# The gated delta rule of one layer: two chunks of 128 tokens instead of four of 64

## The diff under test

The delta rule runs in 2 chunks of 128 tokens. The inverse of a 128x128 block is formed from its two 64x64 halves after the sixth level (`d_z`, `d_to`). The first chunk starts from no state, so only one state per head is made, and it is copied by ScalarE. The products of keys with keys and queries give whole 128x128 tiles, and the decays come from cumulative sums turned into rows. `some(steps, n)` and `scale_dve` are called in other places; their totals are the same.

```diff
--- before.py
+++ after.py
...
-        d_kg, d_ke, d_vt = S(4, 16, 128), S(5, 16, 128), S(6, 16, 128)
-        d_dt, d_pm = (flat(wP[:, i:i + 8, :]).rearrange("p (a b) -> p a b", b=64) for i in (0, 8))
-        d_gm, d_qk, d_at = S(8, 16, 64), S(8, 16, 64), S(7, 16, 64)
+        d_kt, d_vt = S(5, 16, 128), S(6, 16, 128)
+        d_dt, d_at, d_qk, d_iv = wP, S(7, 16, 128), S(8, 16, 128), S(2, 16, 128)
         d_tm, d_tt = S(1, 16, 64), S(1, 32, 64)[:, 16:32, :]
-        d_iv = S(2, 16, 128)
-        d_kc, d_st, d_vn = S(7, 16, 128), S(1, 8, 128), S(4, 8, 128)
+        d_pm, d_z = S(4, 16, 64), S(4, 32, 64)[:, 16:32, :]
+        d_kc, d_st = S(7, 8, 128), S(1, 8, 128)
+        d_vn = [S(4, 16, 128)[:, 8 * m:8 * m + 8, :] for m in range(2)]
...
+            def sums_by_row(i):
+                p = fill_bank(e, ("d_de", i), ("d_df", i))
+                e.wait_ge(*on("d_eg"))
+                for j, g, h, m in tiles(i):
+                    t = tr(e, p[:, j * 128:j * 128 + 128], d_gc[:, m * 8 + h:m * 8 + h + 1].broadcast_to([128, 128]))
                 t.then_inc(*P.up("d_de", i))
...
-            def products(i):
-                p = fill_bank(e, ("d_kk", i), ("d_at", i))
-                p2 = fill_bank(e, ("d_kq", i), ("d_qk", i))
-                for j, g, h, m in blocks(i):
-                    for y, o in ((d_k, p), (d_q, p2)):
-                        for c in (0, 64):
-                            a = m * 128 + c
-                            t = mm(e, o[c:c + 64, j * 64:j * 64 + 64], d_k[:, h, a:a + 64], y[:, h, a:a + 64], True, True)
-                t.then_inc(*P.up("d_kq", i))
+            def products(h):
+                p = fill_bank(e, ("d_kq", h), ("d_qk", h))
+                for m in range(2):
+                    a = h * 256 + m * 128
+                    t = mm(e, p[:, m * 256:m * 256 + 256].rearrange("p (x n) -> p x n", x=2), d_k[:, h, m * 128:m * 128 + 128],
+                           slab[:, 0:2, a:a + 128], True, True)
+                t.then_inc(*P.up("d_kq", h))
...
             sums()
-            for i in range(2):
-                differences(i)
             unit_pe(3)
+            sums_by_row(0)
+            sums_by_row(1)
             ada_sum_pe(e, 8)
             unit_pe(4)
+            sums_by_row(2)
+            sums_by_row(3)
             ada_turn_pe(e, 8)
...
-            products(0)
-            products(1)
-            for i in range(4):
+            for h in range(8):
+                products(h)
+            for i in range(2):
                 decays(i)
...
-                    if lv < 5:
-                        p = fill_bank(e, ("d_u", lv, i), ("d_tm", lv, i))
+                    p = fill_bank(e, ("d_u", lv, i), ("d_tm", lv, i))
...
-                    if lv < 5:
-                        for j, g, h, m in blocks(i):
-                            for c in (0, 64):
-                                t = mm(e, p[c:c + 64, j * 64:j * 64 + 64], d_tt[c:c + 64, g, :], d_pm[c:c + 64, g, :], True,
-                                       True)
-                        t.then_inc(*P.up("d_u", lv, i))
+                    for j, g, h, m in blocks(i):
+                        for c in (0, 64)[0:2 if lv < 5 else 1]:
+                            t = mm(e, p[c:c + 64, j * 64:j * 64 + 64], d_tt[c:c + 64, g, :], d_pm[c:c + 64, g, :], True, True)
+                    t.then_inc(*P.up("d_u", lv, i))
                     for j, g, h, m in blocks(i):
                         for c in (0, 64):
                             t = mm(e, p2[c:c + 64, j * 64:j * 64 + 64], d_pm[c:c + 64, g, :], d_tt[c:c + 64, g, :], True,
...
-            for i in range(4):
+            for i in range(2):
+                p = fill_bank(e, ("d_z", i), ("d_zc", i))
+                e.wait_ge(*on("d_tm", 5, i))
+                for j, g, h, m in blocks(i):
+                    t = mm(e, p[64:128, j * 64:j * 64 + 64], d_at[0:64, g, 64:128], d_tm[0:64, g, :], True, True)
+                t.then_inc(*P.up("d_z", i))
+            for i in range(2):
+                p = fill_bank(e, ("d_to", i), ("d_toc", i))
+                e.wait_ge(*on("d_zc", i))
+                e.wait_ge(*on("d_tt", 5, i))
+                for j, g, h, m in blocks(i):
+                    t = mm(e, p[0:64, j * 64:j * 64 + 64], d_z[64:128, g, :], d_iv[64:128, g, 64:128], True, True)
+                t.then_inc(*P.up("d_to", i))
+
+            def values(m, i):
+                p = fill_bank(e, ("d_va", m, i), ("d_vn", m, i))
+                e.wait_ge(*on("d_toc", i))
+                for j in range(4):
+                    h = 4 * i + j
+                    t = mm(e, p[:, j * 128:j * 128 + 128], d_iv[:, 2 * h + m, :], d_vt[:, 2 * h + m, :], j == 0,
+                           m == 0 and j == 3, True)
+                if m == 0:
+                    t.then_inc(*P.up("d_va", m, i))
+
+            def decayed_keys(i):
                 p = fill_bank(e, ("d_kc", i), ("d_kcc", i))
-                e.wait_ge(*on("d_tt", 5, i // 2))
-                for j, g, h, m in tiles(i):
-                    t = mm(e, p[:, j * 128:j * 128 + 128], d_kg[:, g, :], d_iv[:, g, :], True, True)
+                for j in range(4):
+                    h = 4 * i + j
+                    t = mm(e, p[:, j * 128:j * 128 + 128], d_kt[:, 2 * h + 1, :], d_iv[:, 2 * h + 1, :], True, True)
                 t.then_inc(*P.up("d_kc", i))
 
...
-                    values(c + 1)
+            def state(i):
+                p = fill_bank(e, ("d_up", i), ("d_st", i))
+                e.wait_ge(*on("d_vn", 0, i))
+                for j in range(4):
+                    h = 4 * i + j
+                    t = mm(e, p[:, j * 128:j * 128 + 128], d_kt[:, 2 * h, :], d_vn[0][:, h, :], True, True)
+                t.then_inc(*P.up("d_up", i))
+
+            def less_state(i):
+                e.wait_ge(*on("d_kcc", i))
+                e.wait_ge(*on("d_st", i))
+                for j in range(4):
+                    h = 4 * i + j
+                    t = mm(e, bank("d_va", 1, i)[:, j * 128:j * 128 + 128], d_kc[:, h, :], d_st[:, h, :], False, j == 3, True)
+                t.then_inc(*P.up("d_va", 1, i))
+
+            def from_state(i):
+                p = fill_bank(e, ("d_o", 1, i), ("d_oT", 1, i))
+                for j in range(4):
+                    h = 4 * i + j
+                    mm(e, p[:, j * 128:j * 128 + 128], d_st[:, h, :], d_q[:, h, 128:256], j == 0, False, True)
+
+            def outputs(m, i):
+                p = bank("d_o", 1, i) if m else fill_bank(e, ("d_o", 0, i), ("d_oT", 0, i))
+                e.wait_ge(*on("d_vn", m, i))
+                for j in range(4):
+                    h = 4 * i + j
+                    t = mm(e, p[:, j * 128:j * 128 + 128], d_vn[m][:, h, :], d_qk[:, 2 * h + m, :], m == 0 and j == 0,
+                           j == 3, True)
+                t.then_inc(*P.up("d_o", m, i))
+
+            values(0, 0)
+            values(0, 1)
+            decayed_keys(0)
+            decayed_keys(1)
+            state(0)
+            state(1)
+            values(1, 0)
+            values(1, 1)
+            outputs(0, 0)
+            outputs(0, 1)
+            less_state(0)
+            less_state(1)
+            from_state(0)
+            from_state(1)
+            outputs(1, 0)
+            outputs(1, 1)
...
+                if n in (2, 3):
+                    for i2 in (2 * n - 4, 2 * n - 3):
+                        x = flat(d_dt[:, 4 * i2:4 * i2 + 4, :])
+                        e.wait_ge(*on("d_df", i2))
+                        afn(e, x, x, ACT.Exp).then_inc(*C.up("d_dt", i2))
...
+            for i in range(2):
+                e.wait_ge(*on("d_z", i))
+                afn(e, flat(d_z[64:128, 8 * i:8 * i + 8, :]), bank("d_z", i)[64:128, :], ACT.Copy, scale=-1.0).then_inc(
+                    *C.up("d_zc", i))
+            for i in range(2):
+                e.wait_ge(*on("d_to", i))
+                afn(e, d_iv[0:64, 8 * i:8 * i + 8, 64:128], eight(bank("d_to", i)[0:64, :]), ACT.Copy).then_inc(
+                    *C.up("d_toc", i))
+            for i in range(2):
                 e.wait_ge(*on("d_kc", i))
                 afn(e, flat(d_kc[:, 4 * i:4 * i + 4, :]), bank("d_kc", i)[:, :], ACT.Copy, scale=-1.0).then_inc(
                     *C.up("d_kcc", i))
-            for c in range(4):
-                e.wait_ge(*on("d_o", c))
-                afn(e, d_oT[:, :, c * 64:c * 64 + 64], bank("d_o", c)[:, :].rearrange("p (h i) -> p h i", h=8),
-                    ACT.Copy).then_inc(*C.up("d_oT", c))
-                if c == 0:
-                    e.preload_act_table_set(LN_EXP)
-            heads_act(e, "d_n", d_oT, 8, S(8, 8, 256), S(8, 8, 256), 1.0 / 128, lambda i: ("d_oT", 3))
+            for i in range(2):
+                e.wait_ge(*on("d_up", i))
+                afn(e, flat(d_st[:, 4 * i:4 * i + 4, :]), bank("d_up", i)[:, :], ACT.Copy).then_inc(*C.up("d_st", i))
+            for m in range(2):
+                for i in range(2):
```

(190 more changed lines are left out.)

12 lines of the change are left out of this document (4 added, 8 removed).

## The program it belongs to

```python
def gated_deltanet_mixer(h, w_in, conv_w, a_log, dt_bias, o_norm, w_out):
    proj = h @ w_in
    qkv = silu(causal_dwconv(proj[..., :GDN_QKV_W], conv_w))
    ...                                  # q, k l2-normed; beta; g = log decay
    o = gated_delta_chunked(q, k, v, g, beta)
    o = gated_rmsnorm(o, gate, o_norm)
    return o.reshape(B, S, GDN_V_W) @ w_out

def gated_delta_chunked(q, k, v, g, beta):      # C = 64 in the reference
    qc = chunks(q) * DK ** -0.5
    gc = jnp.cumsum(chunks(g), axis=-1)         # within a chunk
    decay = where(incl, exp(gc_i - gc_j), 0)
    a = where(strict, (k_beta @ kc.T) * decay, 0)
    t_mat = inverse(a + eye)                    # unit lower triangular
    w_val = t_mat @ v_beta
    k_cum = t_mat @ (k_beta * exp(gc))
    attn = (qc @ kc.T) * decay
    k_end = kc * exp(g_last - gc)
    def step(state, xs):
        v_new = w_i - kc_i @ state
        o_i = q_i @ state + at_i @ v_new
        state = state * dl_i + ke_i.T @ v_new
        return state, o_i
```

## The kernel as it stood

| | before |
|---|---|
| timed, median of 3 | 1758.96 us (1755.07 to 1759.44) |
| profiled execution, span | 1754.7 us |
| TensorE busy | 1689.4 us (96%) |
| VectorE busy | 779.0 us (44%) |
| ScalarE busy | 304.0 us (17%) |
| mean granted clock of TensorE | 0.988 |
| HBM traffic | 576.87 MB, mean 329 GB/s |
| end of the last level of the inverse in TensorE's timeline | about 839 us |
| end of the last chunk's output products | about 878 us |

### One profiled run, no edit

The page is one execution under the profiler, slowest core; times in us unless marked ns, Lnnn a source line. Parts: engine busy times, 40 slices in busy tenths (PEclk is TensorE's granted clock), DMA queues, the critical chain, the costliest instruction groups (busy, mean ns, idle before and its releaser), DMA issues.

```text
span 1754.7 us, 25224 instructions
## 1 busy us (share of the span) xinstructions
PE 1689.4 (96%) x10173; PEld 1048.5 (60%) x10173; DVE 779.0 (44%) x1579; ACT 304.0 (17%) x660; POOL 45.8 (3%) x86
## 2 busy tenths in 40 slices
PE   7999999999999999999999999999999999999998
PEld 3876644454444438888946544544444377778884
DVE  2658522222221217886874222222122367746864
ACT  1111401000000003341123100000000232321121
POOL 0100000000000000000000000000000000000000
PEclk9999999999999999999999999999999999999999
DMA  9978799999999997784386999999999886323421
GB/s 401 380 283 352 329 424 424 425 424 425 424 425 425 425 405 290 285 338 176 108 325 261 420 425 424 425 424 425 424 425 415 362 349 246 120 96 136 153 78 50
DMA packets 82093, 576.87 MB, mean 329 GB/s; under 512 B 9133, under 2 KB 11437, under 8 KB 12849
## 3 DMA queue, kind: packets, MB, share of 16 engines
q1 hardware_dynamic: 70992, 494.74, 68.4%
q0 software_dynamic: 10976, 80.43, 11.9%
HBM read 574.08 MB, written 1.06 MB: 328 GB/s over the span
## 4 chain that ended last, share of the span: by engine, by line
PE 61%; DMA 16%; SPq 15%; DVE 4%; issue 2%; ACT 1%; DVEq 0%
PE ps L341 58%; SPq L1639 13%; DMA slab<-in_moe_gu 8%; DMA cst<-in_moe_gu 3%; DMA wbuf<-in_moe_gu 2%; PE ps L345 2%; SPq L1661 1%; DMA wbuf<-in_ev_in 1%; DVE hma L568 1%; DMA wbuf<-in_ada 1%; SPq L1653 1%; ACT slab L348 1%; DVE gds L789 0%; PE ps L466 0%; DVE hma L353 0%
## 5 line engine op out<-in xcount | busy, mean ns | idle before, releaser
L341 PE MATMUL ps<-slab 128*128 128x128 f32 (+9 forms) x3272 | 560.2, 361 | 8.5 <-DMA slab<-in_moe_gu 8.0
L341 PEld LDWEIGHTS ps<-slab 128*128 128x128 f32 (+4 forms) x3272 | 351.4, 171 | 184.4 <-issue 161.1
L341 PE MATMUL ps<-hma,wbuf 128*128 128x256 f32 (+2 forms) x1584 | 348.2, 379 | 2.6 <-DVE hma L353 1.6
L341 PEld LDWEIGHTS ps<-hma,wbuf 128*128 128x128 f32 (+1 forms) x1584 | 290.2, 190 | 49.7 <-issue 9.3
L341 PE MATMUL ps<-wbuf,slab 128*32 128x512 f32 (+2 forms) x1048 | 299.0, 610 | 9.3 <-DMA wbuf<-in_moe_gu 8.6
L348 ACT ACTIVATE slab<-ps 128x256 f32<-128x256 f32 (+3 forms) x114 | 51.0, 464 | 869.0 <-PE ps L341 850.3
L341 PEld LDWEIGHTS ps<-wbuf,slab 128*32 128x32 f32 (+2 forms) x1048 | 91.4, 135 | 149.0 <-issue 129.9
L1907 DVE TENSOR_TENSOR slab<-ps,slab 128x256 f32<-128x256 f32 x44 | 18.7, 425 | 363.1 <-ACT slab L348 363.1
L568 DVE SCALAR_TENSOR_TENSOR hma<-wbuf,cs,hma 128x1024 f32<-128x1024 f32 x102 | 130.8, 1283 | 15.3 <-DMA wbuf<-in_ada 11.7
L341 PE MATMUL ps<-cst,slab 128*32 128x512 f32 (+5 forms) x596 | 127.7, 471 | 7.9 <-DMA cst<-in_moe_gu 7.9
L341 PE MATMUL ps<-hma,slab 128*32 128x512 f32 (+1 forms) x264 | 125.5, 616 | 5.8 <-DMA hma<-in_moe_gu 4.1
(11 more groups left out here) (299 smaller groups left out, 1434.9 us busy)
## 6 DMA issues: line engine op xcount, KB each, us to landing
wbuf<-in_moe_gu SPq DMA_DIRECT2D x121, 1024.0 KB, 22.0
wbuf<-in_ada POOLq DMA_DIRECT2D x60, 1024.0 KB, 6.9
slab<-in_moe_gu SPq DMA_DIRECT2D x45, 1024.0 KB, 25.3
cst<-in_moe_gu SPq DMA_DIRECT2D x41, 1024.0 KB, 23.9
wbuf<-in_moe_d SPq DMA_DIRECT2D x39, 1024.0 KB, 26.6
slab<-in_moe_d SPq DMA_DIRECT2D x35, 1024.0 KB, 25.3
hma<-in_moe_gu SPq DMA_DIRECT2D x31, 1024.0 KB, 24.5
wbuf<-in_od_in SPq DMA_DIRECT2D x30, 1024.0 KB, 5.0
```

The costliest lines, as they stand in the source:

```text
L341: return e.matmul(o, lhsT, rhs, start=start, stop=stop, skip_group_check=skip)
```

## Measured

Run time went down by 0.84%.

The kernel with two chunks took 1742.49 us (median of four runs, 1739.78 to 1745.43) against 1758.28 us for the kernel before, a ratio of 0.9916 with an interval of 0.9901 to 0.9930. It is faster by 15.8 us; 1748.5 us was predicted, with a range of 1741 to 1756.

The account below looks back on a forecast made before the run. The prediction took TensorE's number of instructions to bound this half of the delta layer. Its terms, 22 - 4 - 5 - 3 = 10 us off, led to 1748.5 us, with a range of 1741 to 1756.

Parts of the forecast that it names:

- three places: Costs set against the rule's saving: longer two-chunk products 4 us, the inverse's seventh level 5 us, late second modulation sum 3 us.
- The rival: In the rule: the saving is the serial chain of state and VectorE's updates between chunks, not record count; no chance given.
- Two-chunk products: Key and query products: 32 records of 256 columns, 7.1 us against 3.95; with waits and fewer decays, about 4 us added.
- The projections: Before the products: no time change was counted; decays holding more banks here were named only as a possible stall.
- The seventh level of the inverse: End of the inverse: two serial rounds between TensorE and ScalarE and the half update at level five add about 5 us.
- The rule: Delta rule on TensorE: 304 records in 38.8 us become 128 in about 16.5 us, saving 22 us.
- The late modulation sum: In the output product: steps moved behind the gate make VectorE late for the second modulation sum, adding about 3 us.
- The gain passes on: Experts' layer after the delta layer: its transfers start as buffers free, so they come earlier by about the same amount.

## Looking back

### Why the range held and the point missed by 6 us

The prediction was that the delta layer is bound by the number of TensorE's matmuls, that 22 us of them go, that 12 us are given back in three places, and that the net 10 us reach the end of the program. Measured were 15.8 us, from 1758.28 to 1742.49 us, inside the range and 6 us below the point. (10 us off the 1758.96 us that it started from are 1749.0 us; it put down 1748.5.)

The main cause of the gain is as it was put: the number of matmul records in the rule, which are fewer by 176. Four chunks of 64 needed 304 records, two of 128 need 128, and a record costs 0.114 us in the new kernel and 0.117 us in the old one although the new ones do up to four times the work. At full clock the rule went from 35.5 to 14.6 us, 20.9 us less. With the two-chunk rule's own arithmetic cut into 256 records of half the columns the rule took 28.8 us and the kernel 1755.66 us, level with the kernel before (ratio 0.9996). The rival, that the waits between the chunks were what four chunks cost, falls: with the kernel before reading ready data in place of state and new values, the rule still took 37.4 us, 1.7 us of it lower clock (the granted clock of TensorE was 0.83 for 10 us, where 1.00 is 2.4 GHz and 0.50 is 1.2 GHz).

One price for every size is not the whole rule, even in this kernel. The price held where the weights or the moving tile had 128 columns and neither had more: 0.113 us a record with 64 moving columns in the run with 256 records, 13.1/112 = 0.117 us with 128 rows of 64 columns as weights and 128 moving columns, 6.1/48 = 0.127 us with 64 rows of 128 columns. Records of 256 moving columns took 7.07/32 = 0.22 us. And the old products, with 64 columns of weights and 64 moving columns into alternating halves of the output, took 3.95/128 = 0.031 us each.

The Trainium skill, on its page "TensorE: Matmul & The Clock Gate", in the section "LDWEIGHTS (loading the stationary operand)", says that a weight load takes its number of columns over 1.2 in ns, and that the number of rows does not matter. That gives an estimated 107 ns for 128 columns and 53 ns for 64. The trace agrees on the rows and on the difference, not on the length: a load of 128 columns is shown with 192 ns for 128 rows and 188 ns for 64 rows, one of 64 columns with 137 ns, 55 ns less. The loads overlap with one another, one each 14.4/128 = 0.113 us in the new rule. The shorter loads of 64 columns made no record cheaper (0.117 us), so the load alone does not set the price; what does in those records no run here shows.

The table follows TensorE through the layer in two pairs of profiles, each of the kernel before and the kernel after, in us. It starts at the cumulative sums early in the layer and ends at the first long run of 512-column matmuls of the experts' layer that follows (941.6 and 944.1 us before, 927.5 and 929.7 us after).

| stretch | first pair, before to after | second pair | predicted |
|---|---|---|---|
| sums to products | 101.5 to 99.8 | 103.1 to 99.8 | 0 |
| products to level one | 15.7 to 17.8 | 15.7 to 17.8 | +4 |
| level one to the rule | 31.9 to 38.0 | 34.7 to 39.0 | +5 |
| the rule | 38.8 to 14.6 | 35.5 to 14.6 | -22 |
| behind the rule | 63.2 to 65.5 | 62.7 to 68.5 | +3 |
| sum | -15.4 | -12.0 | -10 |

Term by term:

- *Two-chunk products, +4 us.* Put at twice its size: it is 2.1 us. The matmuls are longer by 3.1 us as counted and the decays shorter by 0.9 us, but VectorE kept pace head by head (0.87 us each), so the tail of waits that was added did not exist.
- *The projections, nothing.* This was left out and gave 1.7 us, since the sums and differences take fewer records in the new form; in the second pair the kernel before also ran part of it at a granted clock of 0.91.
- *The seventh level of the inverse, 5 us.* It takes 5 to 6 us of TensorE's time at full clock, but that is not what it costs. With it left out the kernel took 1740.24 us, against 1740.85 and 1742.49 us in two timings with it: 0.6 to 2.3 us. The rule then waits for VectorE's modulation steps and for ScalarE instead, 3.4 us more. The step that failed is to add a length on the busiest engine as if nothing else were due at that time.
- *The rule, -22 us.* Right in kind, and close in size by luck: two errors cancel. The row of 38.8 us held 3.4 us of lower clock, which the prediction read as records (0.13 us each), and the new rule was put at 16.5 us with a stall or two where it took 14.6 us without any. At full clock the saving is 20.9 us.
- *The late modulation sum, +3 us.* The wait is there, 4.1 us in both profiles, with a stretch at half clock behind it (8.8 us for what takes 7.1 us). The cause was named too narrowly: with the sum taken one part of the output product later that wait vanished and the kernel was slower, 1745.86 us, for TensorE waited 8.6 us for the same engine. VectorE's steps, which wait for modulation weights (3.4 and 1.3 us in the kernel after), set the end of the layer. They end at 901.2 us, 12.3 us earlier than the 913.5 us of the kernel before, while the rule ends 16.3 us earlier: that is where 4 us went. In the second pair the two are 16.2 and 20.2 us earlier, 4 us again. (The table shows 2.3 us for the first pair, as the kernel before lost 1.8 us behind that point to a half-clock stretch from 918 to 925 us, and 5.8 us for the second, where the kernel after lost as much.)
- *The gain passes on.* It does: from the last line of the table to the end of the program all seven profiles that can be compared take 811.0 to 813.8 us.

Net, 10 us were predicted for the layer and 12.0 and 15.4 us measured. The medians differ by 15.8 us, and by 15.6 us in the repetition (1756.44 to 1740.85). Much of the distance goes with the granted clock, which the prediction left out. In the first pair the kernel before lost 3.4 us to lower clock in the rule and 1.8 us behind it; without them the 15.4 us are 10.2. Over all executions on record the mean granted clock is 0.988 in 21 of the kernel before and 0.991 in 8 of the kernel after (0.9882 and 0.9906). As an estimate from these, the clock withheld 0.0118 x 1757 = 20.7 us before and 0.0094 x 1742 = 16.4 us after. That is at most 4.3 us of the gain, for a lower clock during a wait costs nothing. So the predicted 10 us stand close to the gain at full clock, and they do so with terms that were off by up to 2 us in the table and offset one another. Whether the new kernel keeps more clock by its nature, or the executions happened to fall so, stays open.

### What to carry to other kernels

Where TensorE streams small float32 matmuls with a fresh weight load for each, first read from the trace which shapes share a price. Where they do, as here with up to 128 columns on either side and 128 on one of them, count the records and not the work in them: doubling the chunk size from 64 to 128 cost nothing in each record and more than halved their number, as terms that exist only between chunks went too. Records of 64x64 blocks (5.36/171 = 0.031 us) and of 256 moving columns (0.22 us) had prices of their own. Before adding up what a change costs on the bound engine, look which other engine is due next at that point: a new stretch there may cost less than its length, and the removal of a wait may only move it. Read the granted clock beside a busy stretch before dividing it by its number of records.

### What the runs showed of the hardware beyond that

A stretch at 1.2 GHz can fall into a stream of matmuls that has no gap: the clock was at half from about 867 to 874 us in the kernel before, with TensorE busy throughout since 840 us, and in a second profile of the same kernel that place ran at full clock. Behind waits of 4.1 us TensorE ran the next 7.1 us of matmuls in 8.5 to 8.8 us in both profiles of the kernel after. With the modulation sum taken later, the clock fell to half after 4 us of a wait of 8.6 us and stayed there for 16 us of work behind it (0.50 from 902 to 922 us, with TensorE busy for 9.7 us between 910 and 920 us). In the first profile of the kernel after, with waits of 4.1 and 2.0 us apart from each other in the same part of the layer, no window of 10 us from 880 to 940 us is under 0.86. Shorter waits are no rule for keeping the clock, though: behind a wait of 2.1 us in the kernel before it was at half from 918 to 925 us.
